# Weight units of a decoder step: one 128-partition transfer each, or two of 64 partitions

## The diff under test

A unit that isn't in `FINE` is fetched by two transfers, of partitions 0 to 63 and 64 to 127, issued one behind the other. Both count on the slot's semaphore, so a landed unit raises it by 32 instead of 16, and `landings(n)`, which ScalarE and SyncE wait for, counts in 32s. The bytes, the rows of 8 KB, the order of the units and the pacing are as before.

```diff
 def landings(n):
 
-    return 16 * (n // RAW + 1 - sum(f % RAW == n % RAW for f in FINE if f < n))
+    return 32 * (n // RAW + 1 - sum(f % RAW == n % RAW for f in FINE if f < n))
...
                     for k in range(UK):
                         sp.dma_start(raw[:, n % RAW, k_part(k)], unit_src(n)[:, k_part(k)]).then_inc(s.part_in[n][k], 16)
                 else:
-                    sp.dma_start(raw[:, n % RAW, :], unit_src(n)).then_inc(s.raw_in[n % RAW], 16)
+                    for rows in (slice(0, P // 2), slice(P // 2, P)):
+                        sp.dma_start(raw[rows, n % RAW, :], unit_src(n)[rows, :]).then_inc(s.raw_in[n % RAW], 16)
```

## The computation

```python
hn = rms_norm(hp, norm1_g)
bg, cg, xc, q, k, v = split(hn @ w_in)                      # w_in 2048 x 4608
u = cg * xc;  cy = short_conv(u, conv_w)
ao = attn(rope(q), rope(k), v, window=128, sinks)
hp = hp + concat(rms_norm(bg * cy), rms_norm(ao)) @ w_out   # w_out 2048 x 2048
hn = rms_norm(hp, norm2_g)
hp = hp + (silu(hn @ w_gate) * (hn @ w_up)) @ w_down        # 2 x 2048 x 5632, 5632 x 2048
y = rms_norm(hp, final_norm_g)
```

## The kernel as it stood

| | |
|---|---|
| time, median of 3 runs | 600.94 us (600.56 to 614.29) |
| profiled execution: its own time; span of the slowest core | 599.27 us; 597.5 us |
| spans of the eight cores | 594.1 to 597.5 us |
| busy: PE, VectorE, ScalarE | 561.9 us (94%), 479.5 us (80%), 419.7 us (70%) |
| granted TensorE clock, mean of each core | 0.981 to 0.986 |
| HBM read, per core | 195.08 MB |

### One profiled run, no edit

How to read it: one execution, slowest core, us unless ns; L and a number is a source line. 1 busy time by engine, 2 the same in 40 slices (tenths; PEclk the granted TensorE clock), 3 DMA queues, 4 the chain that set the end, 5 groups by cost and what they waited for, 6 DMA issues and landing times.

```text
span 597.5 us, 8346 instructions; the slowest of 8 cores (594.1 to 597.5 us)
## 1 busy us (share of the span) xinstructions
PE 561.9 (94%) x2572; PEld 339.6 (57%) x2572; DVE 479.5 (80%) x431; ACT 419.7 (70%) x457; POOL 28.8 (5%) x32
## 2 busy tenths in 40 slices
PE   5899999999898999999899898998989999999995
PEld 3676666666555565665555554555545655555452
DVE  2669989879889788887878777778778878788785
ACT  3877669987868677776666665666657686577774
POOL 1001000508000000000000000000000000000000
PEclk9999999999989899999999998999989999999999
DMA  8999999999999999999999999999999999999992
GB/s 238 335 340 341 336 337 344 339 337 344 338 333 343 336 348 341 338 338 340 343 343 344 337 341 341 343 338 320 313 325 338 334 339 340 342 337 343 336 325 92
DMA packets 29526, 196.58 MB, mean 329 GB/s; under 512 B 3604, under 2 KB 4302, under 8 KB 6188
## 3 DMA queue, kind: packets, MB, share of 16 engines
q1 hardware_dynamic: 28862, 195.25, 96.4%
q10 hardware_dynamic: 366, 0.37, 0.3%
q0 software_dynamic: 256, 0.42, 0.2%
HBM read 195.08 MB, written 0.95 MB: 328 GB/s over the span
## 4 chain that ended last, share of the span: by engine, by line
DMA 65%; PE 25%; DVE 4%; issue 3%; ACT 2%; SPq 1%; DVEq 0%; ACTq 0%
DMA raw<-w_ff_in 41%; DMA raw<-w_down_in 22%; PE bank L441 8%; PE bank L442 8%; PE bank L450 7%; DMA raw<-w_in_in 2%; DVE w_lo L1024 2%; ACT w_hi L736 1%; PE bank L516 1%; PE bank L487 0%; DVE score L1130 0%; DVE stat L1136 0%; SPq L417 0%; PE bank L538 0%; DVE h L1161 0%
## 5 line engine op out<-in xcount | busy, mean ns | idle before, releaser
L1024 DVE TENSOR_TENSOR w_lo<-raw,w_hi 128x2048 fp32r<-128x2048 f32 (+2 forms) x279 | 426.6, 1565 | 94.9 <-ACT w_hi L736 93.4
L736 ACT ACTIVATE w_hi<-raw 128x2048 fp32r<-128x2048 f32 (+2 forms) x280 | 361.2, 1324 | 146.0 <-DMA raw<-w_ff_in 56.0
L441 PE MATMUL bank<-w_hi,hn_hi 128*67 128x512 f32 x352 | 140.6, 400 | 0.0
L442 PE MATMUL bank<-w_hi,hn_lo 128*67 128x512 f32 x352 | 140.2, 398 | 0.0
L450 PE MATMUL bank<-w_lo,hn_hi 128*67 128x512 f32 x352 | 96.5, 396 | 0.0
L441 PE MATMUL bank<-w_hi,f_hi 128*67 128x512 f32 x176 | 70.2, 399 | 1.0 <-ACT w_hi L736 0.8
L442 PE MATMUL bank<-w_hi,f_lo 128*67 128x512 f32 x176 | 69.1, 393 | 0.0
L450 PEld LDWEIGHTS bank<-w_lo,hn_hi 128*67 128x67 f32 x352 | 49.3, 140 | 34.2 <-issue 2.2
L442 PEld LDWEIGHTS bank<-w_hi,hn_lo 128*67 128x67 f32 x352 | 49.0, 139 | 32.3 <-issue 1.4
L441 PEld LDWEIGHTS bank<-w_hi,hn_hi 128*67 128x67 f32 x352 | 48.8, 139 | 32.4 <-issue 1.2
L441 PE MATMUL bank<-w_hi,x_hi 128*67 128x512 f32 (+1 forms) x160 | 64.8, 405 | 2.6 <-ACT w_hi L736 2.2
(11 more groups left out here) (169 smaller groups left out, 282.2 us busy)
## 6 DMA issues: line engine op xcount, KB each, us to landing
raw<-w_ff_in SPq DMA_DIRECT2D x88, 1024.0 KB, 12.2
raw<-w_down_in SPq DMA_DIRECT2D x42, 1024.0 KB, 9.2
raw<-w_in_in SPq DMA_DIRECT2D x35, 1024.0 KB, 12.6
raw<-w_out_in SPq DMA_DIRECT2D x16, 1024.0 KB, 12.4
raw<-w_down_in SPq DMA_DIRECT2D x8, 256.0 KB, 7.4
x_t<-x_t_in SPq DMA_DIRECT2D x1, 1170.0 KB, 10.7
raw<-w_in_in SPq DMA_DIRECT2D x4, 256.0 KB, 6.3
x_t<-x_t_in SPq DMA_DIRECT2D x1, 390.0 KB, 4.6
```

The lines of the kernel that those rows point to most:

```text
L441: mm(out, a_hi[:, k0 + k, cols], w, start=first and k == 0, stop=False)
L442: mm(out, a_lo[:, k0 + k, cols], w, start=False, stop=False)
L736: act.activation(w_hi[:, n % SPLIT, cols], raw[:, n % RAW, cols], ACT.Copy).then_inc(s.hi_made, 1)
L1024: dve.tensor_tensor(w_lo[:, n % RAW, cols], raw[:, n % RAW, cols], w_hi[:, n % SPLIT, cols].bitcast(F32), ALU.subtract).then_inc(s.lo_made, 1)
```

## A guess before measuring

The weight stream was taken to bound the kernel. Uncrowded bytes at 339 GB/s (403 us), the colliding 0.3 at 190 GB/s (308 us) and 25 us outside the stream gave 736 us, range 600 to 880.

## Timing with the edit

Slower: a run takes 33.2% more time than it did.

| | before | after |
|---|---|---|
| time, median of 6 runs each | 600.81 us | 827.72 us |
| range of these runs | 600.56 to 614.29 | 795.68 to 864.79 |
| profiled execution, its own time; span of the slowest core | 599.27; 597.5 us | 818.17; 816.2 us |
| spans of the eight cores | 594.1 to 597.5 us | 706.2 to 816.2 us |

The kernel became slower by a third or more: the ratio is 1.3319, 95% interval 1.3274 to 1.3364, and that of the two medians is 1.378. The ratio and its interval come from executions that count as undisturbed, for the new kernel only the two fastest (795.68 and 805.68 us), so they say nothing of its spread of 9% from one execution to the next. The cores, which had ended within 3.4 us of each other, now end within 110 us. The profile after is that of core 3, the slowest.

The account below looks back on a forecast made before the run.

Parts of the forecast that it names:

- the stream bounds the kernel: Weight stream, 200 to 570 us: DMA share 0.99 to 1.00 at 337 to 339 GB/s, 65% of the chain of waits.
- issues and completions cost a few us at most: SyncE's 181 added issues and a second set of completion counts per unit: a few us at most.
- the 16 engines crowd when all of them write the same 64 partitions: Destination of each half unit: all 16 engines write the same 64 partitions, then the other 64, at 190 GB/s in step.
- The sum, 736 us: Whole kernel: 403 + 308 + 25 = 736 us, with 0.3 of the bytes colliding.
- The crowded rate: Half written by all engines in step: 190 GB/s, from 24 GB/s per eight partitions; the whole stream takes 1027 us.
- The share of bytes that collide: Weight stream: 0.3 by judgement, the rest at 339 GB/s (576 us for all); 0 gives 601 us, 0.62 gives 880.
- the 25 us outside the stream: Part of the 600.94 us before the change that lies outside the stream's 576 us: 25 us.
- engines drift within four queued units: Weight stream: some engines write the first half while others write the second; colliding share put at 0.3.

## Afterwards

### Why the prediction was right, and which of its terms were mis-sized

**The main cause.** The kernel took 827.72 us instead of 600.81 because each transfer of the weight stream was confined to the lower or the upper 64 of the 128 partitions, and the 8 KB rows of such transfers took 488 ns in the mean instead of 383. With the same two transfers of 64 partitions, four rows of 8 KB for each engine, and the same issues and completions, but sent to the even and then the odd partitions, the kernel took 603.72 us, 1.0013 times its time before. With these destinations and the source read in contiguous halves exactly as in the change, the ratio was 1.0024 (0.9975 to 1.0074). So neither the number of transfers, nor 64 rows, nor the reading side costs it, and the destination does.

**That the stream bounds the kernel, right.** The prediction read DMA at 0.99 of its time and 337 to 339 GB/s as the limit. After, the slowest core moved 234 GB/s between 200 and 570 us, its DMA engines still busy all the time, and ScalarE waited for each of the 88 feed-forward units. PE, busy 95% of its time before, fell to 72%: it waited for the stream. That DMA has 91% of the chain of waits is no proof of this, as it has 89% in the kernel with two transfers to alternate partitions, which lost nothing.

**That issues and completions cost a few us at most, right.** It was measured by the alternate partitions: 0.7 us between the medians, with issues of 532 ns each. In the change an issue by SyncE grew from 328 to 521 ns, and there are two for a unit, but that is 1 us in a unit's 3 us, while the engines still have queued units to work on.

**That the 16 engines crowd when all of them write the same 64 partitions: the place is shown, the way they crowd is not.** Rows of 8 KB went from mostly 309 ns to a spread that ends at about twice that. Four transfers of 32 partitions gave 842.96 us when the lower 64 partitions were filled before the upper ones, and 765.58 us when lower and upper quarters took turns, with nothing but the order changed. Which engine writes which partition isn't in the trace, so that it is engines sharing a group of eight partitions was argued and not shown. It even led astray once: on that ground alternate partitions were expected to crowd a little, at 620 to 760 us, and they took 603.72. The Trainium skill, "SBUF — State Buffer", section "Door 1: The DMA port swizzle", says that partitions 0 to 63 reach only eight of the 16 ports. The runs are in line with it but show no ports: on the slowest core, halves of the partitions moved 234 GB/s from 200 to 570 us and 226 from 600 to 700. That is above the 196 GB/s that this section of the Trainium skill gives for one transfer of 1 MiB. The Trainium skill, "SBUF — State Buffer", section "Can I just issue two DMAs to hit both halves?", says "The only way to hit all 16 ports is one transfer spanning all 128 partitions". The halves issued one behind the other bear that out on the slowest core after its first stretch. The other cores moved 253 to 305 GB/s from 200 to 570 us, and the fastest reached 351 GB/s in one slice. Two transfers of every second partition held the full rate throughout, 331 to 335 GB/s from 300 to 560 us, though neither covers all 128. There the measurement decides.

**The sum, 736 us against 828: two terms off, in opposite directions, and one left out.** The crowded rate was put at 190 GB/s, eight times the highest rate seen per eight partitions. That rate was seen in a stream over all 128 partitions, so it bounds what eight of them take from below only. The slowest core settled at 226 GB/s (from 600 to 700 us). The whole stream at that rate is 195.25 MB / 226 GB/s = 864 us, not 1027. The share of bytes that collide was put at 0.3, a judgement with no row behind it. With the 25 us outside the stream it comes out as (828 - 25 - 576) / (864 - 576) = 0.79, an estimate solved from the measured time. With the measured rate and the share of 0.3 the sum would have been 403 + 259 + 25 = 687 us, so that it came as near as 736 is in part luck.

The reason given for a small share, that engines drift within four queued units, failed. The rate does go up at times (332 GB/s in the slowest core's fourth slice, 351 in the fastest core's best) but comes back down, to about 230 GB/s on both. With the pacing taken away, and 28.8 instead of 14.0 us to land, the kernel still took 817.58 us. The term left out is that the time is that of the slowest core. The cores used to agree within 3.4 us; now each finds its own share, and in the profiled execution they end between 706.2 and 816.2 us. Over the six executions the mean of the eight cores is 742 to 788 us, still above the 736; the metric takes the last core.

**What stays open.** How the engines get into each other's way, and why alternate partitions free them wholly while four transfers whose order alternates between the halves took 765.58 us. Contiguous 64 partitions across the middle (32 to 95) were not tried, so covering both halves isn't parted from the step of two. Also open is why the engines fall back into crowding after a better stretch, and why one core does so sooner than another. Depth of the queue isn't the reason; nothing else was tried.

### What to carry to other kernels

When a stream is cut into more transfers, look at which partitions each transfer writes at one time, before counting transfers: a second transfer for each unit cost under 1 us in 600, half of the partitions at a time cost 227. If a transfer must cover 64 partitions, alternate ones can keep the full rate (336 GB/s) where transfers of contiguous halves ran at 234 to 305 by core, and the HBM side needs no change for it. A DMA share near 1 says nothing about rate: read it with GB/s and with the time of one packet. Nor does DMA's share of the chain of waits: it was 91% in the slow kernel and 89% in one of the old speed.

### What the runs showed of the hardware that was not expected

- Transfers to every second partition ran like transfers to all: 336 GB/s from 200 to 570 us, with a median of 309 ns for a row of 8 KB, as before.
- The crowding isn't steady: one core began at 321 GB/s (60 to 120 us) and settled at 226 to 234, another began below 240, rose to 351 and fell back to 228, and cores of one execution ended 110 us apart.
- While crowded, the long stragglers vanish: the 99th percentile of an 8 KB row fell from 988 to 640 ns although the mean rose from 383 to 488.
- Rows of 4 KB instead of 8 KB, at 128 partitions, two transfers to a unit, cost 3.6% (1.0345 to 1.0382), at a mean of 199 ns a row against 383 ns for twice the bytes. Two transfers with rows of 8 KB cost 0.1%.
- An issue of 64 rows took SyncE 521 ns (532 for alternate partitions) where one of 128 rows took 328 ns.
